# The gather of all rows in parts between the chunks of the second block, its tiles taken by pairs of groups

### What is the reference?

```python
def hier_moe(h, w_rg, w_re, w_e_in, w_e_out):   # 4 groups x 8 experts, FF = 256
    ...                                          # top-1 group, top-2 experts in it -> gate
    y = jnp.zeros((b * l, d), f32)
    for e in range(N_EXPERTS):                   # 32
        a, v = jnp.split(xt @ w_e_in[e], 2, axis=-1)
        y = y + gate[:, e:e + 1] * ((jax.nn.silu(a) * v) @ w_e_out[e]).astype(f32)
    return y.reshape(b, l, d).astype(h.dtype)
```

### What was edited?

Banks 1, 2, 3 and 6 hold the gathered groups instead of 0 to 3, since bank 0 is that of `hidden`. Groups 0 to 3 are gathered after block 0. Block 1's chunk 0 follows, then groups 4 and 5, chunk 1, groups 6 and 7, chunk 2, the key rows (and in layer 0 the read weights), chunk 3, and both combines. VectorE takes the four tiles of block 1 for two k at a time, as soon as both groups of the pair are in `xs`, so that each chunk waits for its own pair. The starts of the tiles are loaded ahead of the first pair.

```diff
--- before.py
+++ after.py
@@ -361,6 +361,7 @@
 
 
         XS_EARLY, XS_ALL = 4, 4 + KD
+        slot_bank = lambda k: bank[(1, 2, 3, 6)[k % 4]]
         ACT_EARLY, ACT_ALL = 3, 3 + KD // 2
         DVE_EARLY, DVE_ALL = 1, 1 + KD // 2
         PERM_ALL = [3, 7]
@@ -452,7 +453,7 @@
 
         block = ctx.enter_context(nc.Block())
 
-        tiles_in = lambda l, b: 2 if b < 1 else len(BLOCKS[l][b]) + SPARE[l]
+        tiles_in = lambda l, b: 2 if b < 1 else (CHUNKS if b == 1 else 1) * (len(BLOCKS[l][b]) + SPARE[l])
 
         def xe_count(l, b):
 
@@ -988,7 +989,7 @@
                     if b == 0:
                         for k in range(0, KD, 2):
                             act.wait_ge(xs_ps, XS_ALL * l + XS_EARLY + k + 1)
-                            a.activation(xs[:, k, 0:SLOTS], bank[k % 4][:, :], ACT.Copy, scale=gains[:, 1 + 2 * l, k:k + 1]).then_inc(xs_act, 1)
+                            a.activation(xs[:, k, 0:SLOTS], slot_bank(k)[:, :], ACT.Copy, scale=gains[:, 1 + 2 * l, k:k + 1]).then_inc(xs_act, 1)
                     if (l, b) == (0, 0):
                         first_read_table()
 
@@ -1665,21 +1666,27 @@
                     for k in (0, 2):
                         with_gain(2, k, k, 2)
 
+                def firsts_of(b):
+
+                    places = ([spare_i[0:1, 0, b:b + 1]] if SPARE[l] else []) + [base_i[0:1, 0, e:e + 1] for e in BLOCKS[l][b]]
+                    return [v.value_load(place, min_val=0, max_val=SLOTS) for place in places]
+
                 def all_rows():
 
                     c.link(v.memset(xs[:, :, SLOTS:], 0.0))
-                    for k in range(1, KD, 2):
+                    firsts = firsts_of(1)
+                    for pair in range(CHUNKS):
+                        k = 2 * pair + 1
                         dve.wait_ge(xs_ps, XS_ALL * l + XS_EARLY + k + 1)
-                        v.tensor_scalar(xs[:, k, 0:SLOTS], bank[k % 4][:, :], gains[:, 1 + 2 * l, k:k + 1], None, ALU.mult).then_inc(xs_dve, 1)
+                        v.tensor_scalar(xs[:, k, 0:SLOTS], slot_bank(k)[:, :], gains[:, 1 + 2 * l, k:k + 1], None, ALU.mult).then_inc(xs_dve, 1)
+                        dve.wait_ge(xs_act, ACT_ALL * l + ACT_EARLY + pair + 1)
+                        dve.wait_ge(xs_dve, DVE_ALL * l + DVE_EARLY + pair + 1)
+                        for q, first in enumerate(firsts):
+                            v.tensor_copy(xe[:, k - 1:k + 1, q * TILE:(q + 1) * TILE], xs[:, k - 1:k + 1, bass.ds(first, TILE)]).then_inc(xe_ok, 1)
 
                 def take(b):
 
-                    places = ([spare_i[0:1, 0, b:b + 1]] if SPARE[l] else []) + [base_i[0:1, 0, e:e + 1] for e in BLOCKS[l][b]]
-                    firsts = [v.value_load(place, min_val=0, max_val=SLOTS) for place in places]
-                    if b == 1:
-                        dve.wait_ge(xs_act, ACT_ALL * (l + 1))
-                        dve.wait_ge(xs_dve, DVE_ALL * (l + 1))
-                    for q, first in enumerate(firsts):
+                    for q, first in enumerate(firsts_of(b)):
                         v.tensor_copy(xe[:, :, q * TILE:(q + 1) * TILE], xs[:, :, bass.ds(first, TILE)]).then_inc(xe_ok, 1)
 
                 def take_more(i, r, done):
@@ -1709,7 +1716,6 @@
                     if b == 0:
                         spread(l)
                         all_rows()
-                        take(1)
                         dve.wait_ge(key_ps, l + 1)
                         c.link(v.tensor_copy(perm[:, 0, :], bank[4][:, :]))
                         v.tensor_copy(perm[:, 1, :], bank[5][:, :]).then_inc(key_ok, 1)
@@ -2064,17 +2070,17 @@
                     mm(bank[6][:, 0:64], ident4.rearrange("p q r -> p (q r)"), quarter.rearrange("p q x -> p (q x)"),
                        start=True, stop=True).then_inc(gain_ps, 1)
 
-                def all_rows():
-
-                    pe.wait_ge(perm_ok, PERM_ALL[l])
-                    for k in range(KD):
-                        if k in (2, 3):
-                            pe.wait_ge(ya_ok, 2 * BLK0[l] + k - 1)
-                        if k >= 4:
-                            pe.wait_ge((xs_act, xs_dve)[k % 2], (ACT_ALL * l + ACT_EARLY, DVE_ALL * l + DVE_EARLY)[k % 2] + (k - 4) // 2 + 1)
-                        for t in range(NT):
-                            ins = mm(bank[k % 4][:, :], xn[:, t, k:D:KD], slot_rows[l][:, t, :], start=(t == 0), stop=(t == NT - 1))
-                        ins.then_inc(xs_ps, 1)
+                def slot_group(k):
+
+                    if l == 0 and k == 3:
+                        pe.wait_ge(fold_ok, 6)
+                    if k in (1, 2):
+                        pe.wait_ge(ya_ok, 2 * BLK0[l] + k)
+                    if k >= 4:
+                        pe.wait_ge((xs_act, xs_dve)[k % 2], (ACT_ALL * l + ACT_EARLY, DVE_ALL * l + DVE_EARLY)[k % 2] + (k - 4) // 2 + 1)
+                    for t in range(NT):
+                        ins = mm(slot_bank(k)[:, :], xn[:, t, k:D:KD], slot_rows[l][:, t, :], start=(t == 0), stop=(t == NT - 1))
+                    ins.then_inc(xs_ps, 1)
 
                 def key_rows():
 
@@ -2165,7 +2171,9 @@
                     spare_q = pe.value_load(spare_i[0:1, 1, b:b + 1], min_val=0, max_val=2) if SPARE[l] else None
                     ours = BLOCKS[l][b]
                     for c in range(CHUNKS):
-                        if b or c < 2:
+                        if b == 1:
+                            pe.wait_ge(xe_ok, xe_count(l, 1) - (CHUNKS - 1 - c) * (len(ours) + SPARE[l]))
+                        elif b or c < 2:
                             pe.wait_ge(xe_ok, xe_count(l, b) - (1 - c if b == 0 else 0))
                         else:
                             pe.wait_ge(xs_act, ACT_ALL * l + c)
@@ -2173,12 +2181,23 @@
                         place = chunk_place(l, CHUNKS * b + c)
                         extra = [spare_in(place, spare_q)] if SPARE[l] else []
                         hidden(extra + [in_chunk(place, q) for q in range(len(ours))], TILE, (2 * c, 2 * c + 1)).then_inc(h_ps, 1)
-                        if b and c in (1, 2):
+                        if b == 1 and c < 2:
+                            for k in (2 * c + 4, 2 * c + 5):
+                                slot_group(k)
+                        if b == 1 and c == 2:
+                            key_rows().then_inc(key_ps, 1)
+                            if l == 0:
+                                pe.wait_ge(raw_in, 64)
+                                pe.wait_ge(fold_ok, 7)
+                                pe.wait_ge(xs_dve, DVE_ALL)
+                                for m in range(2):
+                                    read_weights(m)
+                        for t in (0, 1) if b == 1 and c == 3 else (c - 1,) if b > 1 and c in (1, 2) else ():
                             pe.wait_ge(ya_ok, 2 * n)
                             pe.wait_ge(pick_ok, n)
-                            if (l, b, c) == (0, 1, 2):
+                            if (l, b, t) == (0, 1, 1):
                                 pe.wait_ge(read0_ok, 2)
-                            combine(1 - par, b == 1, False, [c - 1]).then_inc(comb_ps, 1)
+                            combine(1 - par, b == 1, False, [t]).then_inc(comb_ps, 1)
                         if l == 0 and c == 2:
                             table(b, 0)
                     extra = [spare_v(b)] if SPARE[l] else []
@@ -2195,13 +2214,9 @@
                     if b == 0:
                         pe.wait_ge(routed, 2 * l + 2)
                         fullest = pe.value_load(most_i[0:1, 0:1], min_val=0, max_val=SLOTS)
-                        all_rows()
-                        key_rows().then_inc(key_ps, 1)
-                        if l == 0:
-                            pe.wait_ge(raw_in, 64)
-                            pe.wait_ge(fold_ok, 7)
-                            for m in range(2):
-                                read_weights(m)
+                        pe.wait_ge(perm_ok, PERM_ALL[l])
+                        for k in range(4):
+                            slot_group(k)
                     if l == 0:
                         table(b, 2)
                 final = (NBLK[l] - 1) % 2
```

### What does the profiler show before the change?

How to read it: one execution, slowest core, us unless ns; L and a number is a source line. 1 busy time by engine, 2 the same in 40 slices (tenths; PEclk the granted TensorE clock), 3 DMA queues, 4 the chain that set the end, 5 groups by cost and what they waited for, 6 DMA issues and landing times. The chain is left out here.

```text
span 872.6 us, 11296 instructions
## 1 busy us (share of the span) xinstructions
PE 717.9 (82%) x4427; PEld 379.7 (44%) x4427; DVE 311.0 (36%) x762; ACT 141.7 (16%) x287; POOL 172.3 (20%) x323
## 2 busy tenths in 40 slices
PE   3999979989988985788778557999889977677794
PEld 2888648755453621343433245445352222111221
DVE  2245174521254327254262299024722111111113
ACT  2112213423122110000000222102110000000001
POOL 5110024200044199600005446100000000000000
PEclk9999999999989997798899896999999989888998
DMA  8834220001798799999999940567288999999961
GB/s 247 302 121 169 96 97 1 1 1 41 297 359 249 283 410 382 411 398 400 409 402 405 393 173 2 213 258 291 104 340 329 410 409 409 408 410 408 410 252 49
DMA packets 82633, 234.51 MB, mean 269 GB/s; under 512 B 19216, under 2 KB 19344, under 8 KB 82448
## 3 DMA queue, kind: packets, MB, share of 16 engines
q1 hardware_dynamic: 82576, 233.73, 70.1%
HBM read 232.67 MB, written 1.05 MB: 268 GB/s over the span
## 5 line engine op out<-in xcount | busy, mean ns | idle before, releaser
L2133 PE MATMUL bank<-ring_v,act_gT 128*32 128x512 f32 (+1 forms) x600 | 94.1, 777 | 68.4 <-DMA ring_v<-in_w_expert_out 64.7
L2092 PE MATMUL bank<-ring_w,xe 128*32 128x512 f32 (+1 forms) x1200 | 141.1, 595 | 6.9 <-DMA ring_w<-in_w_expert_in 4.2
L2133 PEld LDWEIGHTS bank<-ring_v,act_gT 128*32 128x32 f32 x600 | 23.1, 138 | 125.8 <-issue 124.4
L2092 PEld LDWEIGHTS bank<-ring_w,xe 128*32 128x32 f32 x1200 | 35.5, 109 | 97.0 <-issue 95.8
L2141 PE MATMUL bank<-yrow,iota_slot 128*128 128x512 f32 x152 | 74.8, 617 | 1.2 <-ACT yrow L987 1.2
L622 POOL TENSOR_TENSOR rstd<-msq,neghalf 128x2 f32<-128x2 f32 x5 | 3.5, 703 | 365.9 <-DVE msq L1059 365.9
L1706 DVE TENSOR_TENSOR act_g<-act_a,bank 128x256 f32<-128x256 f32 x19 | 8.0, 421 | 187.7 <-ACT act_a L982 187.7
L1997 PE MATMUL bank<-xT,ring_w 128*128 128x256 f32 x320 | 73.2, 392 | 1.8 <-issue 1.5
L1997 PEld LDWEIGHTS bank<-xT,ring_w 128*128 128x128 f32 x320 | 62.9, 198 | 11.4 <-issue 1.9
L2294 PE MATMUL bank<-ring_w,xn 128*128 128x512 f32 x128 | 57.1, 604 | 0.0
L2141 PEld LDWEIGHTS bank<-yrow,iota_slot 128*128 128x128 f32 x152 | 25.9, 189 | 50.6 <-issue 50.6
(11 more groups left out here) (430 smaller groups left out, 998.0 us busy)
## 6 DMA issues: line engine op xcount, KB each, us to landing
ring_w<-in_w_expert_in SPq DMA_DIRECT2D x32, 2048.0 KB, 14.4
ring_v<-in_w_expert_out SPq DMA_DIRECT2D x64, 1024.0 KB, 14.1
ring_w<-in_w_expert_in SPq DMA_DIRECT2D x40, 1536.0 KB, 18.4
ring_w<-in_w_in_even SPq DMA_DIRECT2D x7, 2048.0 KB, 8.8
ring_w<-in_w_glu SPq DMA_DIRECT2D x4, 2048.0 KB, 16.0
ring_w<-in_w_out_even SPq DMA_DIRECT2D x2, 2048.0 KB, 7.7
ring_w<-in_w_expert_in SPq DMA_DIRECT2D x4, 1024.0 KB, 18.8
res<-in_x SPq DMA_DIRECT2D x8, 128.0 KB, 2.9
```

What stands on the lines that cost most here:

```text
L2092: ins = mm(bank[0][q * rows:(q + 1) * rows, :], xe[:, k, q * rows:(q + 1) * rows], w(k), start=(k == 0), stop=(k == KD - 1))
L2133: ins = mm(bank[2 + h][q * rows:(q + 1) * rows, :], act_gT[:, k, q * rows:(q + 1) * rows], w(k, h), start=(k == 0), stop=(k == 1))
```

### How long did it take before?

| | |
|---|---|
| median of 3 runs | 880.55 us (876.58 to 882.74) |
| profiled execution, own time | 874.37 us |
| its span | 872.6 us |
| TensorE matmul busy | 717.9 us (82%) |
| VectorE busy | 311.0 us (36%) |
| ScalarE busy | 141.7 us (16%) |
| GpSimd busy | 172.3 us (20%) |
| moved by DMA | 234.51 MB, mean 269 GB/s over the span |
| gathers of all rows (first matmul) | 280.61 us (layer 0), 636.54 us (layer 1) |

### Faster or slower?

The edit saved 0.74% of the run time.

The changed kernel took 872.25 us (median of 20 runs, 868.75 to 875.06) and the kernel before 879.21 us (20 runs, 872.36 to 889.52). The ratio is 0.9926, 95% interval 0.9905 to 0.9947: 6.5 us less.

What follows compares the result with a forecast made beforehand. Around both gathers the DMA of expert weights, not TensorE, was taken as the bound; 2.4 us (layer 1) plus 1.2 us (layer 0) make 3.6 us less, 880.55 to 877 us, range 869 to 882.5.

Steps and rivals of the forecast that it cites:

- the gap would mostly move behind block 1: Layer 1: first load issued about 11 us earlier, ahead of the 7.3 us gap; 4 to 5 us of gap opens behind block 1.
- block 1 would end about 2 us earlier: Block 1 loses only waits, so its outputs are done about 2 us earlier; layer 1's product ends about 669.6 instead of 671.6.
- The term of layer 1, 2.4 us: Gather of layer 1: of the 7.3 us DMA gap, 4 to 5 us reopens behind block 1, so 2.4 us are saved.
- The term of layer 0, 1.2 us: Gather of layer 0: the fourth 2 MB load can't start before 318, against 319 before, so 1.2 us are saved.
- time added to block 1 would be paid in full behind it: Behind block 1, each layer: if block 1 ends 2 us later than before, the DMA gap is paid in full there.
- strongest way to the other side: Block 1's chunks wait for VectorE's pairs and the combine, ending 2 us later than before in each layer: 884 us.
- the loads behind the gap wait for the end of block 1: Layer 1: four early loads are through at 666; the next wait for block 1's product to end, about 669.6.
- VectorE's copies and GpSimd's tables would fit: Block 1: VectorE's smaller copies fit behind each 3.5 us pair; GpSimd's layer 0 tables start some 5 us later, with slack.

### Why was the prediction right in its mechanism and short in its size?

The main cause: the DMA of the expert weights sets the time of both expert stages, and its idle time beside the gather fell. Around the gather of layer 1 it fell from about 7.3 to 4.8 us and that stage became 3.1 us shorter (207.15 to 204.09); around that of layer 0 it fell from about 6.3 to 4 us and that stage became 3.8 us shorter (200.16 to 196.39). Together that is 6.8 us, beside a measured difference of 6.5 (879.21 to 872.25 us, ratio 0.9926) and of 4.2 in a second series (ratio 0.9952, 0.9918 to 0.9987). Forecast were 3.6 us less. The second series alone does not tell that from 4.2, so the shortfall is read from the stages. The gap could only shrink because both its limits moved: the first loads whose places block 1 frees are issued earlier, and block 1 ends earlier.

**That the gap would mostly move behind block 1: right.** Forecast was a new gap of 4 to 5 us in layer 1; it measured 4.8. With the gather put back in one piece the first loads came 6.9 us later in layer 1 and 3.0 in layer 0, and the kernel was no slower (868.67 us, ratio to before 0.9895). The split as such brings nothing; key rows behind chunk 2, combines behind chunk 3 and tiles by pairs, all three together, do.

**That block 1 would end about 2 us earlier: nearly.** It was 1.7 us in layer 1 and 0.6 in layer 0. The split itself costs 0.9 us of it.

**The term of layer 1, 2.4 us: somewhat short.** The gap shrank by about 2.5 us and the stage lost 3.1. Beside a second profile of the kernel before, in which TensorE's clock fell ahead of block 1 and the stage took 209.51 us, it lost 5.4.

**The term of layer 0, 1.2 us: the step that failed.** The stage lost 3.8 us. The first part was sized rightly: block 2's second product started 54.8 us behind the gather instead of 56.1. But the sum stopped there, as if the rest of the stage only shifted: the DMA was read as running at full share but for one gap in each layer, and layer 0 had a second, small one. The same product then took 5.22 us instead of 6.31. Windows around it, before and then after (span, busy us of each engine, granted clock, DMA share, GB/s):

```profile
340.00:342.00 2.00, 2.00 (x16) 0.62 (x12) 1.97 (x4) 0.60 (x1) 1.92 (x4) 0.50 1.03 412
342.00:344.00 2.00, 2.00 (x24) 0.62 (x20) 1.90 (x5) 0.60 (x1) 1.86 (x5) 0.95 1.01 406
344.00:346.00 2.00, 2.00 (x24) 0.54 (x16) 1.90 (x5) 0.00 (x0) 1.84 (x5) 1.00 0.71 252
346.00:348.00 2.00, 2.00 (x12) 0.68 (x4) 0.33 (x1) 0.00 (x0) 1.84 (x6) 1.00 0.85 276
```

```profile
340.00:342.00 2.00, 2.00 (x24) 0.67 (x20) 1.90 (x5) 0.60 (x1) 1.84 (x4) 0.99 1.02 410
...
344.00:346.00 2.00, 2.00 (x18) 0.63 (x11) 1.93 (x4) 0.00 (x0) 1.84 (x4) 1.00 0.95 332
346.00:348.00 2.00, 2.00 (x12) 0.59 (x14) 1.93 (x4) 0.00 (x0) 1.84 (x5) 1.00 0.99 375
```

Before, TensorE worked at the lower of its two clock levels until 342 us (after a wait of 8.99 us for weights), and the next loads, which wait for this product, came so late that a second gap of about 1.0 us opened in the DMA at 344 to 348. After, the clock is back at 340 us and 0.2 us of that gap is left. So these loads come 2.4 us earlier. The further 1.4 us come over the rest of the stage, 0.5 of them in the block of the second gap. Behind it the DMA is as busy as before but moves a little more (before, then after):

```profile
380.60:420.60 40.00, 32.62 (x226) 16.10 (x227) 18.32 (x52) 2.35 (x5) 0.00 (x0) 0.91 1.02 406
420.60:460.60 40.00, 28.40 (x199) 14.43 (x201) 17.73 (x48) 2.35 (x5) 0.00 (x0) 0.84 1.02 405
```

```profile
382.00:422.00 40.00, 31.13 (x222) 16.57 (x221) 17.02 (x45) 2.73 (x6) 0.00 (x0) 0.91 1.02 408
422.00:462.00 40.00, 30.37 (x209) 14.36 (x209) 16.26 (x47) 3.16 (x6) 0.00 (x0) 0.83 1.03 408
```

By our estimate from these rates that is about 0.7 us over 100 us. Why the rate is higher was not tested, so this part can be luck.

**That time added to block 1 would be paid in full behind it: right in the stages.** The prediction's strongest way to the other side was that block 1 would wait for the pairs and the combine and end 2 us later, for 884 us. It did not come about, but its price did: with four matmuls more (3.4 us in each layer) behind the combines, the stages grew by 5.1 and 3.4 us, and the kernel by 5.0 us (874.35 to 879.36).

**That the loads behind the gap wait for the end of block 1: right, but this is one of two limits.** With the starts loaded early and both combines behind chunk 3 in the kernel before, block 1 of layer 0 ended 1.9 us earlier, and the next product started at 56.0 us instead of 56.1. There the other limit held: the loads freed inside block 1 came no sooner. With the key rows late too but the tiles taken whole, TensorE waited 1.95 and 2.06 us ahead of block 1, its clock fell, and block 1 ended 1.2 to 2.2 us later than before: 876.96 us, ratio 0.9977 (0.9949 to 1.0005). Added one by one these parts shortened the stages by 0.5 us at most; with the pairs as well, and the gather in one piece, by 7.7 us.

**That VectorE's copies and GpSimd's tables would fit: right.** No chunk of block 1 waited for its pair. The late key rows make TensorE wait 1.12 us for `pick` in layer 1, which the prediction had only as a risk. GpSimd started 5.0 us later behind the gather, and TensorE never waited for it there.

What stays open: the profiles of the changed kernel are 2.3 us longer ahead of layer 0's gather and 3.5 us longer between the expert stages, so that the profiled spans differ by 1.9 us only. Both repeat in a second profile of either kernel. The second lies in TensorE, which stands 3.01 us ahead of the last combine of layer 0 and then drives the first matmuls of S5 at the lower clock. Timeline of the changed kernel:

```profile
495.29 3.67 PE L2147 MATMUL bank<-yrow,iota_slot 128*128 128x512 f32 x8 [3.01 <-issue]
...
506.73 5.50 PE L2267 MATMUL bank<-u_g,ring_w 128*64 128x64 f32 x128 [2.62 <-ACT u_g L1025]
```

The same lines before are 1.20 us of waiting for ScalarE and 3.95 us. With the gather in one piece they are 1.08 and 3.95, and with the whole change and four matmuls more that wait is 0.63, so it is no price of late key rows, pairs or the split. In the kernel before with only the starts loaded early, the wait is 1.83 us and the stretch between the expert stages 161.57 us, longer than in the changed kernel (159.24). Nor is the first stretch a price of the change: it is 58.12 us, against 56.99 before and 59.25 after, in the kernel before with two matmuls added in layer 1 alone. That combine stands behind a branch. The Trainium skill, page "Runtime: NRT & Kernel Launch", section "Instruction fetch mechanics", says that a taken branch to a target outside of what is prefetched stalls until the target is fetched; the row agrees in that nothing else ended the wait, but the branch is the same in all these kernels, so it does not tell why it costs more in one of them. Whether the timed runs carry these 5.7 us too can't be read from them: the median of before lies 4.8 us above its profiled execution, that of the changed kernel does not. Filling the wait ahead of block 1 of layer 1 in the kernel before with two matmuls left its time level (ratio 1.0002, 0.9966 to 1.0038), which is too wide to tell whether a fall of the clock there, 1.7 us, is part of those 4.8 us.

### What carries over to other kernels?

When a queue in fixed order is the limit and has a gap, look for both of its ends: what lets the next load start, and what the load after those waits for. Moving work from ahead of the first to between the two only moves the gap; it shrinks when waits go and when both ends come earlier, and a part that moves one end alone can measure as nothing. Carry the sum one block further than the gap, since the stage behind it may have a small gap of its own that closes with it.

### What did the runs show of the hardware?

Waits of about 2 us of TensorE can cost twice: once as waits and once by the clock. After 1.95 and 2.06 us of idle time, three chunks took 7.05 us instead of 5.36, and after 2.36 us, two chunks took 5.34 us in one profile of the kernel before, but 3.64 in the other. The Trainium skill, page "TensorE: Matmul & The Clock Gate", section "What's actually happening", says that "the default state is throttled, and activity releases the throttle"; the profile with 5.34 us agrees (a granted clock of 1.00 ahead of the wait, 0.60 and 0.54 behind it, and 1.00 again once the two chunks had run). That the clock does not fall after every such wait is shown by the profile with 3.64 us, where it stayed at 1.00.

Profiles of one kernel repeat in most stretches to 0.2 us, also where they differ from those of another kernel by 2.3 and 3.5 us in a part whose code is the same. A difference in one profiled pair that repeats is thus not yet a price of the change; here the kernel with the gather in one piece, and the rest of the change, had the second stretch at 155.83 us, as before (155.77).
